# Forget gate's product in native float32 behind the first block of the even mixer, in four column groups

**Trace summary.** One profiled execution on the slowest core, in us unless ns is written; L12 is line 12 of the kernel. 1 busy time (PEld: TensorE's weight loads), 2 busy tenths in 40 slices (PEclk: granted clock), 3 DMA queues, 4 the chain that ended last, 5 costly groups with the idle time before them and its releaser, 6 DMA issues.

```text
span 1926.6 us, 22961 instructions
## 1 busy us (share of the span) xinstructions
PE 1888.5 (98%) x8741; PEld 1548.6 (80%) x8741; DVE 950.5 (49%) x1254; ACT 694.6 (36%) x1019; POOL 919.7 (48%) x412
## 2 busy tenths in 40 slices
PE   7999899999999999999999999999999999999999
PEld 6777788888888878678788888888888878888887
DVE  7877965444421248554564444213855474445201
ACT  4556433232323344443633232222234543223211
POOL 2565645444444444645454445445445544544442
PEclk9999999999999999999999999999999999999999
DMA  5241122323323323014133232333233223232222
GB/s 178 66 126 46 65 88 88 106 90 90 103 80 102 117 67 104 29 66 131 66 97 99 87 109 84 102 99 95 86 131 109 73 81 109 87 109 87 99 85 80
DMA packets 165176, 178.93 MB, mean 93 GB/s; under 512 B 4696, under 2 KB 152656, under 8 KB 164849
## 3 DMA queue, kind: packets, MB, share of 16 engines
q1 hardware_dynamic: 162092, 172.10, 27.9%
q10 hardware_dynamic: 3013, 5.84, 1.0%
HBM read 175.83 MB, written 2.10 MB: 92 GB/s over the span
## 4 chain that ended last, share of the span: by engine, by line
PE 59%; issue 22%; POOL 11%; DVE 5%; ACT 2%; SPq 1%; POOLq 0%; DMA 0%; DVEq 0%; ACTq 0%
PE acc L524 18%; PE acc L526 18%; PE acc L525 18%; POOL w_lo L2327 10%; PE aux L601 1%; POOL prob_e L2418 1%; DVE prod L1356 1%; SPq L449 0%; PE acc L893 0%; PE aux L524 0%; DVE a_lo L1164 0%; PE aux L658 0%; PE aux L526 0%; PE aux L525 0%; POOL xp L2407 0%
## 5 line engine op out<-in xcount | busy, mean ns | idle before, releaser
L2327 POOL TENSOR_TENSOR w_lo<-w_raw,w_hi 128x1024 fp32r<-128x1024 f32 x324 | 797.8, 2483 | 878.4 <-ACT w_hi L1861 878.4
L524 PE MATMUL acc<-a_hi,w_hi 128*128 128x512 f32 (+1 forms) x1480 | 583.0, 394 | 2.1 <-DVE a_lo L1164 1.4
L526 PE MATMUL acc<-a_hi,w_lo 128*128 128x512 f32 (+1 forms) x1480 | 577.6, 390 | 0.0
L525 PE MATMUL acc<-a_lo,w_hi 128*128 128x512 f32 (+1 forms) x1480 | 577.5, 390 | 0.0
L1861 ACT ACTIVATE w_hi<-w_raw 128x1024 fp32r<-128x1024 f32 x326 | 327.0, 1051 | 447.7 <-PE acc L526 418.0
L524 PEld LDWEIGHTS acc<-a_hi,w_hi 128*128 128x128 f32 (+1 forms) x1480 | 278.1, 188 | 72.0 <-issue 8.9
L526 PEld LDWEIGHTS acc<-a_hi,w_lo 128*128 128x128 f32 (+1 forms) x1480 | 278.0, 188 | 59.1
L525 PEld LDWEIGHTS acc<-a_lo,w_hi 128*128 128x128 f32 (+1 forms) x1480 | 278.3, 188 | 58.8 <-issue 1.2
L524 PE MATMUL acc<-h_hi,w_hi 128*128 128x512 f32 x528 | 205.8, 390 | 0.0
L526 PE MATMUL acc<-h_hi,w_lo 128*128 128x512 f32 x528 | 205.4, 389 | 0.0
L525 PE MATMUL acc<-h_lo,w_hi 128*128 128x512 f32 x528 | 205.4, 389 | 0.0
(11 more groups left out here) (426 smaller groups left out, 2310.5 us busy)
## 6 DMA issues: line engine op xcount, KB each, us to landing
w_raw<-in_w_gate SPq DMA_DIRECT2D x22, 1024.0 KB, 5.1
w_raw<-in_w_up SPq DMA_DIRECT2D x22, 1024.0 KB, 5.1
w_raw<-in_w_down SPq DMA_DIRECT2D x16, 896.0 KB, 5.0
w_raw<-in_hy_w_in SPq DMA_DIRECT2D x12, 1024.0 KB, 5.6
w_raw<-in_ffn_w_gate SPq DMA_DIRECT2D x11, 1024.0 KB, 5.2
w_raw<-in_ffn_w_up SPq DMA_DIRECT2D x11, 1024.0 KB, 5.0
w_raw<-in_e_w_in SPq DMA_DIRECT2D x10, 1024.0 KB, 5.1
w_raw<-in_xa_wkv SPq DMA_DIRECT2D x8, 1024.0 KB, 5.0
```

Source lines behind the costliest of these rows:

```text
L524: nc.tensor.matmul(o, l_hi, r_hi, start=start, stop=False)
L525: nc.tensor.matmul(o, l_hi, r_lo, start=False, stop=False)
L526: return nc.tensor.matmul(o, l_lo, r_hi, start=False, stop=stop)
L2327: nc.gpsimd.tensor_tensor(w_lo[s][:, half], w_raw[s][:, half], w_hi[s][:, half].bitcast(F32), ALU.subtract)\
```

**Starting point.**

| | before |
|---|---|
| median of three runs | 1929.16 us |
| the profiled execution's own time | 1928.36 us |
| its span | 1926.6 us |
| granted TensorE clock, mean | 0.997 of full speed |
| PE busy | 1888.5 us, 98% of the span |
| DVE / ACT / POOL busy | 49% / 36% / 48% |
| POOL L2327, low part of half a weight block | x324, mean 2483 ns |
| PE L524 / L525 / L526, one pass of 128x512 | mean about 390 ns, one started each 0.227 us |

**Computes.**

```python
def even_mixer(h, w_in, b_f, g_v, w_s, b_s, g_qn, g_kn, w_out):     # h = rms_norm(x, g_mix)
    z = h @ w_in                                   # 1024 -> 2 * 512 + 3 * 512 + 8
    uv = gelu(z[..., :1024]); u, v = uv[..., :512], uv[..., 512:]
    q, k, vv = three slices of 512, each split into 8 heads of 64
    f_logit = z[..., 2560:] + b_f                  # 8 columns: the forget gate
    log_f = log_sigmoid(f_logit)
    q = rms_norm(q, g_qn); k = rms_norm(k, g_kn)
    y_a = chunk_gmlp(u, v, g_v, w_s, b_s)          # spatial product in blocks of 128 tokens
    y_b = forgetting_attention(q, k, vv, log_f)
    return concatenate([y_a, y_b]) @ w_out
```

**Patch.** The 8 columns of the forget gate no longer come as a weight block. ScalarE's queue loads them into 64 columns of `row_small`, VectorE multiplies them by the gain, and TensorE multiplies them with `x` itself, in native float32: 8 products, one for each 128 channels, on four groups of 32 columns of the array, two products summed in each group. They stand behind the first u block. VectorE adds the four partial results, with 8 rows each, behind the roots. The 8-column block goes from the lists of the loads, splits and products, and with it one `split_next` on ScalarE ahead of the gate's logarithm. The spatial products move from behind the second token tile of the first q block to behind that whole block.

```diff
+    w_gate = row_small[:, 64:128].rearrange("p (k h) -> p k h", k=KT)
...
-    FOX_BLOCK = 18 + FT + 12 + 11 + 2
+    FOX_BLOCK = 18 + FT + 12 + 10 + 2
...                                                     TensorE
+        def forget_gate():
+            operand()
+            bank = open_aux("gate")
+            for first in (0, 4):
+                for g in range(4):
+                    last = nc.tensor.matmul(bank[32 * g:32 * g + HEADS, :], w_gate[:, first + g, :], x[:, first + g, :],
+                                            start=first == 0, stop=first == 4)
+            last.then_inc(aux_ready, 1)
+
         wide_block(a_hi, a_lo, inside=even_sums, wait_from=0)
+        forget_gate()
         wide_block(a_hi, a_lo, between=even_roots)
         pe.wait_ge(in_even, 16 * 4)
         transposes("w_sp", [w_sp[:, g, :] for g in range(4)])
         token_blocks(a_hi, a_lo, TT, name="g")
-        wh, wl = block_in(KT, 8, whole=True)
-        bank = open_acc("f")
-        open_acc("f spare")
-        for k in range(KT):
-            last = exact(bank[0:8, :], wh[:, k, :], wl[:, k, :], a_hi[:, k, :], a_lo[:, k, :], k == 0, k == KT - 1)
-        last.then_inc(acc_ready, 2)
-        block_done(2)
-        token_blocks(a_hi, a_lo, TT, name="q", inside=gmlps)
+        token_blocks(a_hi, a_lo, TT, name="q", between=gmlps)
...                                                     VectorE
+        dve.wait_ge(in_gate, 16)
+        for_pe(V.tensor_tensor(w_gate, w_gate, small[:, 80:80 + KT].rearrange("p (k one) -> p k one", one=1)
+                               .to_broadcast([P, KT, HEADS]), ALU.mult))
...
+        partial = take_aux()
+        step(V.tensor_copy(gate[:, :], partial[0:HEADS, :]))
+        for r in (32, 64, 96):
+            (free_aux if r == 96 else step)(V.tensor_tensor(gate[:, :], partial[r:r + HEADS, :], gate[:, :], ALU.add))
         free_aux(V.tensor_copy(rstd[:, :], take_aux()), again=True)
...
-        take_acc()
-        f_bank = acc[:, (n_acc[0] - 1) % 4, :]
-        take_acc()
-        ins = V.tensor_tensor(gate[:, :], f_bank[0:8, :], rstd[0:8, :], ALU.mult)
-        ins.then_inc(acc_free, 2)
-        acc_read.next(2)
-        newest[0] = acc_read
-        settle()
+        step(V.tensor_tensor(gate[:, :], gate[:, :], rstd[0:8, :], ALU.mult))
...                                                     ScalarE
+        act.dma_start(w_gate, ins["e_w_in_2"][0].rearrange("(k p) c -> p k c", p=P)[:, :, 2560:2560 + HEADS]).then_inc(in_gate, 16)
...
-        split_next()
         given()
-        evac.next(2)
         step(S.activation(tmp[4][0:8, :], gate[:, :], ACT.Abs))
...                                                     SyncE
-        wide(w, 2560, 8)
```

More of the change, by code:

```diff
@@ L425, in build @@
     in_half = [sem(f"in_half{h}") for h in range(2)]
-    in_even, in_pool = sem("in_even"), sem("in_pool")
+    in_even, in_pool, in_gate = sem("in_even"), sem("in_pool"), sem("in_gate")
     in_x_again = sem("in_x_again")
```

**Effect.** Run time stayed within half a per cent, up by 0.24%.

The changed kernel takes 1934.09 us (median of 18 runs, 1933.03 to 1935.97), the kernel before took 1929.92 us in the same rounds (18 runs, 1928.31 to 1931.77). The ratio is 1.0024, 95% interval 1.0018 to 1.0031: about 4.2 us slower.

A forecast was written before the change was run, and what follows sets the result against it. The prediction took TensorE to bound the stretch from the g blocks to the transposes of q. It saves 3.5 us of work, but a wait of about 5 us takes back slightly more: 1930.3 us, range 1926.8 to 1933.2.

The forecast's parts named there:

- The new gate product needs about 2 us in place of 5.5: Gate's 8-column product on TensorE: 8 native float32 products on four side-by-side column groups; TensorE loses 3.5 us of work.
- VectorE's chain to the normalized q had no slack: Before the transposes of q: q finished at 747.02, transposes at 747.4; 5.5 us less TensorE work leaves about 4 us wait.
- GpSimd adds to the chain: Low parts of two k blocks fall on VectorE's decays and normalization, costing perhaps 1 to 2 us more than before.
- the forecast without any wait: Case with no TensorE wait ahead of the transposes of q: 1925.7 us.
- a wait of about 5 us: TensorE ahead of the transposes of q: expected wait, taking back the 3.5 us gain and a little more.
- behind it the order is as before: After the wait for normalized q: order unchanged; no further cost given.
- The way to clearly slower: GpSimd halves hit VectorE at each turn, wait grows to 8 us, 1934 us; slower by over 0.2% had chance 0.13.

**Why the prediction was wrong.**

The main cause of the measured 4.2 us is a wait: ahead of the transposes of q TensorE stands idle for 6.0 us until VectorE has normalized q. Behind it come 2.4 us of low TensorE clock, and against both stand 3.5 us that TensorE gained. In the traces, one execution of each kernel: -3.5 + 6.0 + 2.4 = +4.9 us, and their spans differ by 4.8 us.

- *The new gate product needs about 2 us in place of 5.5, since four column groups run side by side.* Right: 1.90 us. In a row, 8 products would have been 7.3 us by the forecast's estimate of about 0.9 us each, so the four groups give 3.8 times. The Trainium skill, TensorEngine Tiling (Array Packing), Theoretical Speedup, gives up to 4 times for four groups; the trace agrees.
- *VectorE's chain to the normalized q had no slack, and the spatial products' later place takes 5.5 us of TensorE work from under it.* Right. With that move alone, the old gate block kept, the wait was 5.8 us and the time 1936.5 us, 0.42% slower than before.
- *GpSimd adds to the chain.* Right, and more than was counted. While GpSimd makes half of a weight block's low part, a VectorE operation took up to 2.2 us longer than its like; these are the hold-ups. Taking VectorE's normalized q from the start of the spatial products, it was ready after 747.02 - 716.50 = 30.5 us before and after 749.81 - 718.27 = 31.5 us now; TensorE came for it after 30.9 and now after 25.6 us. So 5.3 us of the wait are lost cover and 1.0 us a longer chain, less 0.4 us of slack. The logarithm came earlier as forecast (a wait of 1.8 us for it is gone, forecast about 1.5), but the hold-ups grew from 5.8 to 8.5 us, by 2.7 where 1 to 2 were forecast. With GpSimd's low parts of the k blocks made on 16 columns of each half only, and the rest of them left out, no hold-up and no wait were left on the way to q. That kernel took 1925.6 us, 0.15% faster than before, where the forecast without any wait was 1925.7: the gain exists, and without the hold-ups the wait that eats it does not arise.
- *The step that failed: a wait of about 5 us, "and behind it the order is as before".* The order was, the speed was not. The wait was 6.0 us, 1 us over the forecast, and it was priced by its length alone. TensorE stood idle in it, its granted clock fell to 0.50, and the transposes of q and the first products behind them took 2.4 us more. With the gap filled by useless products the transposes started at the same time, ran at 1.00, and the transposes of k stood 2.1 us earlier. The forecast's sum was -3.5 + 5 = 1.5 us, which makes 1930.7 us, a little above the 1930.3 that it gave; with 1 us more of wait and 2.4 us of clock it is 4.9 us, which is what the trace shows. The clock's 2.4 us stood nowhere in it.
- *The way to clearly slower: hold-ups at each turn, a wait of 8 us, 1934 us.* Its time is the measured one by luck. Each of GpSimd's four halves did hit VectorE, but the wait was 6.0 us, and the low clock, which this way did not have, made up the rest.

The wait isn't a matter of the place of one operation. From the spatial products to the transposes of k VectorE was busy for 46.1 of 54.4 us before (the third busy time of the window):

```profile
716.50:770.91 54.41, 54.41 (x265) 45.86 (x265) 46.14 (x88) 26.77 (x39) 24.67 (x10) 1.00 0.29 94
```

Without the half q block TensorE has 48.9 us of work there, which hardly covers VectorE's busy time and what it must wait for. Much of this busy time is hold-up: with the short low parts of the k blocks VectorE was busy for 39.4 us there. With the decays moved behind the normalization of q, the wait went to a bank that VectorE frees (3.9 us, 1933.2 us); moved behind the low parts of q too, it went to the transposes of k (4.8 us, of which 3.8 us are hold-ups of two of the moved operations; 1933.8 us). And with the spatial products left in their old place, the hole was ahead of these (5.4 us for the scaled g, 1933.6 us), since the old gate block had been the work that covered the scaling.

The hold-ups fell on operations with two inputs in SBUF and on tensor_scalar, of 16 elements too, at most one for each of GpSimd's halves; reductions beside a half kept their 0.7 us each (in the changed kernel one of 0.69 us at 711.22, within a half that ran from 711.0 to 713.4). The Trainium skill, SBUF — State Buffer, Who interferes with whom, states this: the port pair that the two engines share is an exclusive lock for a whole instruction, and tensor_reduce never contends on trn2. The traces agree with both: the hold-ups of about 2.1 us are nearly the 2.4 us that a half takes, and the reductions show none.

**What to carry to other kernels.**

A small inefficient block on the busiest engine may be the cover for another engine's latency: before making it cheap, ask what the other engines do meanwhile, and compare their busy time over the whole stretch with what is left of the cover. A forecast wait on TensorE has to be priced with the clock behind it, here 6.0 us of wait and 2.4 us more. If the covered engine is short of time over several stages, reordering its work may only move the wait, here from 6.0 us to 3.9 or 4.8 us in another place; of what was tried here, only taking the hold-ups from it made the kernel faster than before.

**What the runs showed of the hardware that I had not expected.**

Every one of the four gaps of 4.8 to 6.0 us with nothing on TensorE was followed by transposes or spatial products at nearly half speed: 3.68, 3.68 and 3.62 us for 1.91, and 6.74 for 3.81. The gap of 3.9 us that came with the decays behind the normalization of q was, too: the granted clock was 0.50 for the 5 us behind it. A gap of 0.34 us after filling was not. Also, with the gap filled, the mean clock was 0.66 over 5 us at 825 and at 915 us, while the changed kernel kept 1.00 in the same stages, so a saving of some 2 us seen in one place of a trace need not show in the span. The first of these two falls came behind a wait of 1.3 us, which the changed kernel has there too without a fall. The second had no gap ahead of it: TensorE was busy all the time from 906 us on, with the clock at 1.00 until 914 and at 0.50 from 916 to 918. So not every fall of the clock follows a gap. And an operation of VectorE on 8 partitions or of 16 elements is held up by GpSimd for as long as one on 128x512: 2.63 us for 0.42, 2.28 for 0.18.
